# A hybrid decoder layer on eight cores: block 0's mixing between two attention steps, and the first output group chunk by chunk for both halves

### Which function is being tuned?

```python
mod = silu(c) @ w_ada + b_ada
shift, scale, gate = split(mod, 3)
h = rms_norm(x, norm_g) * (1 + scale) + shift
q, k, v, g_attn, u, v_s, g_sgu = split(h @ w_in)
attn = sliding_window_sink_attention(q, k, v, sinks) * silu(g_attn)   # window 128
vn = layer_norm(v_s, ln_g, ln_b)                                      # blocks of 128 tokens
mixed = einsum('gts,bnsgc->bntgc', tril(w_s), vn) + b_s               # "the mixing"
sgu = u * mixed * silu(g_sgu)
y = concatenate([attn, sgu]) @ w_out                                  # 2048 x 2048
x = rms_norm(x + gate * y, final_g)
```

### Which lines change?

VectorE reads out block 0's mixing between attention steps 26 and 27 instead of after both. TensorE's first output group no longer finishes its first bank before it begins the second: it goes through chunks 0 to 7 for both banks, then 8 to 14 for both, then 15 for both, with its waits for GpSimd's products ahead of chunk 8 and of chunk 15. The small work beside the chunks stays with the first bank. All other groups stay as they are.

```diff
@@ VectorE, projection groups @@
             for g in range(GA0, OUT0):
                 for k in steps(g, False):
-                    attend(k)
+                    if g not in MIX_AT or STEP_POS[k][1] <= 4:
+                        attend(k)
                 if g in MIX_AT:
                     mix_add(g)
+                    for k in steps(g, False):
+                        if STEP_POS[k][1] > 4:
+                            attend(k)
@@ TensorE, output groups @@
                 g = OUT0 + j
                 begin(g)
                 e.wait_ge(dve_at, 13 + b if b < 4 else 25 + b)
-                for t in range(2):
-                    w = tile("w%d" % (2 * h + t))
-                    for kc in range(16):
-                        if t == 0 and kc == 8:
-                            e.wait_ge(pool_mix, b + 1)
-                        if t == 0 and b == 0 and kc == 15:
-                            e.wait_ge(pool_ml, 1)
-                        m = mm(bank(2 * pr(g) + t), aT[:, kc, sl(b)], w[:, kc], kc == 0, kc == 15)
-                        if t == 0 and kc < 15:
-                            beside(g, kc)
-                    m.then_inc(pe_o, 1)
+                if j == 0:
+
+                    for k0, k1 in ((0, 8), (8, 15), (15, 16)):
+                        if k0 == 8:
+                            e.wait_ge(pool_mix, 1)
+                        if k0 == 15:
+                            e.wait_ge(pool_ml, 1)
+                        for t in range(2):
+                            w = tile("w%d" % t)
+                            for kc in range(k0, k1):
+                                m = mm(bank(2 * pr(g) + t), aT[:, kc, 0:128], w[:, kc], kc == 0, kc == 15)
+                                if t == 0 and kc < 15:
+                                    beside(g, kc)
+                            if k1 == 16:
+                                m.then_inc(pe_o, 1)
+                else:
+                    for t in range(2):
+                        w = tile("w%d" % (2 * h + t))
+                        for kc in range(16):
+                            if t == 0 and kc == 8:
+                                e.wait_ge(pool_mix, b + 1)
+                            m = mm(bank(2 * pr(g) + t), aT[:, kc, sl(b)], w[:, kc], kc == 0, kc == 15)
+                            if t == 0 and kc < 15:
+                                beside(g, kc)
+                        m.then_inc(pe_o, 1)
                 beside(g, 15)
```

### What does the profiler show before the change?

The page is one execution under the profiler, slowest core; times in us unless marked ns, Lnnn a source line. Parts: engine busy times, 40 slices in busy tenths (PEclk is TensorE's granted clock), DMA queues, the critical chain, the costliest instruction groups (busy, mean ns, idle before and its releaser), DMA issues.

```text
span 594.8 us, 8763 instructions; the slowest of 8 cores (590.7 to 594.8 us)
## 1 busy us (share of the span) xinstructions
PE 517.4 (87%) x2976; PEld 246.6 (41%) x2976; DVE 255.4 (43%) x491; ACT 184.5 (31%) x532; POOL 128.9 (22%) x142
## 2 busy tenths in 40 slices
PE   0345677799999989997999999999997999999992
PEld 0332533344444446743444444444443444444441
DVE  1353211110011135133554655666767555755553
ACT  0556100100101124044554424344555244211121
POOL 5121010100000003001010020220001343577672
PEclk9999577799999989999999999999999899999997
DMA  8999999999979949999995745799562950463313
GB/s 223 224 259 234 157 156 147 164 150 164 152 102 192 142 64 147 164 155 156 156 165 79 103 62 81 91 133 168 88 90 69 189 170 1 186 237 143 141 72 141
DMA packets 61566, 85.03 MB, mean 143 GB/s; under 512 B 1274, under 2 KB 57682, under 8 KB 58196
## 3 DMA queue, kind: packets, MB, share of 16 engines
q0 software_dynamic: 55728, 55.58, 67.6%
q1 hardware_dynamic: 4612, 28.33, 13.6%
q10 hardware_dynamic: 1184, 0.57, 0.5%
HBM read 131.66 MB, written 8.39 MB: 235 GB/s over the span
## 4 chain that ended last, share of the span: by engine, by line
PE 70%; DMA 12%; DVE 6%; issue 4%; ACT 3%; POOL 2%; DVEq 0%; ACTq 0%; another core or an unknown queue 0%; POOLq 0%; SPq 0%
PE pp L779 68%; DMA ring<-w_ada 7%; DMA aT<-x 4%; DMA hTa<-ln_g 2%; PE pp L873 1%; ACT sb_P L508 1%; ACT vn L443 1%; DVE aT L556 1%; DVE pp L656 1%; POOL hTa L421 1%; DVE hTa L559 1%; DVE sb_lnst L725 1%; DVE mrow L559 1%; PE pp L800 1%; DVE sb_nmax L664 1%
## 5 line engine op out<-in xcount | busy, mean ns | idle before, releaser
L779 PE MATMUL pp<-hTa,ring 128*128 128x512 bf16 (+1 forms) x816 | 186.8, 387 | 5.8 <-DVE hTa L556 5.8
L779 PEld LDWEIGHTS pp<-hTa,ring 128*128 128x128 bf16 x816 | 78.6, 100 | 105.8 <-issue 23.6
L779 PE MATMUL pp<-ring,aT 128*128 128x512 bf16 x512 | 115.7, 385 | 5.6 <-DVE mrow L559 5.6
L779 PEld LDWEIGHTS pp<-ring,aT 128*128 128x128 bf16 x512 | 49.8, 99 | 65.9 <-issue 10.2
L499 ACT ACTIVATE sb_P<-sb_P,sb_rden 128x128 bf16<-128x128 bf16 x128 | 40.9, 390 | 97.9 <-DVE sb_rden L671 97.9
L779 PE MATMUL pp<-ring,hTa 128*128 128x512 bf16 (+1 forms) x400 | 65.7, 322 | 0.0
L508 ACT ACTIVATE sb_P<-pp,sb_nmax 128x129 bf16<-128x129 f32 x128 | 45.4, 370 | 32.1 <-DVE sb_nmax L664 32.1
L421 POOL TENSOR_TENSOR hTa<-hTa 128x512 f32<-128x512 f32 x31 | 50.9, 1658 | 13.8 <-DVE hTa L550 11.0
L779 PEld LDWEIGHTS pp<-ring,hTa 128*128 128x128 bf16 x400 | 32.5, 98 | 31.1 <-issue 3.5
L544 ACT ACTIVATE cacta<-hTa 128x512 bf16<-128x512 f32 x32 | 20.2, 631 | 63.8 <-POOL hTa L421 61.3
L800 PE MATMUL pp<-sb_ident,aT 128*128 128x128 bf16 x144 | 16.0, 299 | 25.5 <-DVE aT L556 25.5
(11 more groups left out here) (117 smaller groups left out, 480.4 us busy)
## 6 DMA issues: line engine op xcount, KB each, us to landing
ring<-w_ada POOLq DMA_DIRECT2D x10, 2048.0 KB, 41.7
ring<-w_in POOLq DMA_DIRECT2D x8, 2048.0 KB, 34.8
aT<-x SPq DMA_DIRECT2D x9, 1024.0 KB, 11.3
ring<-w_out POOLq DMA_DIRECT2D x4, 2048.0 KB, 20.7
hTa<-x SPq DMA_DIRECT2D x8, 1024.0 KB, 5.0
y<-hTa SPq DMA_DIRECT2D x7, 1024.0 KB, 4.3
vn<-w_ada POOLq DMA_DIRECT2D x2, 2048.0 KB, 40.5
aT<-w_in POOLq DMA_DIRECT2D x1, 2048.0 KB, 51.3
```

The lines of the kernel that those rows point to most:

```text
L779: return e.matmul(out, lhsT=lhs, rhs=rhs, start=start, stop=stop)
```

### How long did it take before?

| | |
|---|---|
| median of 3 runs | 596.38 us (594.57 to 596.43) |
| profiled execution | 596.36 us, span of its slowest core 594.8 us |
| busy: TensorE, VectorE, ScalarE, GpSimd | 517.4, 255.4, 184.5, 128.9 us |
| spans of the eight cores | 590.7 to 594.8 us |
| mean granted TensorE clock, by core | 0.934 to 0.960 |
| block 0's mixing matmuls on TensorE | 449.05 to 449.66 us |
| TensorE in 440 to 454 us | busy all of it |
| TensorE in 454 to 460 us | 1.61 us busy |
| GpSimd issues the load of w3 | at 456.06 us, for 1.14 us |

### What was expected?

TensorE was taken to set the time where the change acts. Gains of 4.39 and 2.9 us against 1, 0.2 and 1.2 us were summed to 4.6 us less, the tail losing some tenths: 592.0 us, from 589.8 to 595.0.

### Faster or slower?

New time over old: 0.9896, so faster.

The kernel after takes 590.43 us against 596.4 us, a ratio of 0.9896 (95% interval 0.9876 to 0.9917): 6.2 us less, 5.0 to 7.4 by the interval. One of its four executions took 660.73 us, with the cores of one die at a lower granted clock (0.83 to 0.87); the ratio goes by the other three. The profiled execution took 590.14 us, its slowest core 588.6 us; the cores need 584.7 to 588.6 us, where they needed 590.7 to 594.8.

What follows compares the result with a forecast made beforehand.

Steps and rivals of the forecast that it cites:

- the tail: After the summed 4.6 us saving: the tail may lose some tenths of it.
- The main cause: Before the first output group: VectorE mixes right after step 26, so TensorE's 4.39 us stop goes.
- The clock's share: First output group's 13 matmuls after the stop: with the high clock held, 0.22 us each less, 2.9 us more saved.
- What comes back: New waits: 1 us for block 1's mixing bank, 0.2 us at chunk 8, 1.2 us at the next group.
- Waiting for the bank of block 1's mixing: TensorE wants the bank near 460.4, but the gate product ends near 461.2: 1 us of new waiting.
- GpSimd's product for chunk 8: First output group: GpSimd's 1.88 us product ends near 459.1, just when chunk 8 is wanted: 0.2 us.
- The next group: Block 1's mixing follows closer on VectorE and GpSimd: an estimated 1.2 us lost at the next group.
- The last chunk: First output group: the last chunk, ready near 463.3 as before, costs nothing any more.
- The way to the other side: Waits on VectorE and GpSimd stop TensorE, the clock falls later, w3 and the x block hold the rest: 597 us.

### Why was the prediction right?

The forecast was 592.0 us, 4.4 less than before (a sum of 4.6 less some tenths for the tail), with a range of 589.8 to 595.0; 590.43 us were measured, 6.0 us less by the medians. The main cause was named rightly, the costs that come back were put too high. The terms as written also do not give their sum: 4.39 + 2.9 - 1 - 0.2 - 1.2 is 4.9, not 4.6.

**The main cause: TensorE no longer waits for VectorE before the first output group, and so keeps its full clock.** Of the 5.98 us saved between block 0's mixing matmuls and block 2's, the earlier start gives 4.48, the clock 2.88, and new waits take 1.38. Before, TensorE stood for 4.39 us while VectorE went through the second attention step and only then read out block 0's mixing. With the mixing taken between the two steps the group starts 4.48 us sooner: 6.36 us after block 0's mixing matmuls (455.47 - 449.11) instead of 10.84 (459.89 - 449.05).

**The clock's share was right: 2.9 us forecast, 2.88 measured.** The argument was that 13 matmuls ran at 0.44 us instead of 0.22 because of the idle time before them; they gave 2.70, and the 8 mixing matmuls behind them, which the forecast had left out, another 0.18. Before, it took 5.50 us from the start of the output group to block 1's mixing, where 13 matmuls at the full rate take 2.8 (0.2156 us each: 19 take 4.26 us, of which the last one's full length is 0.38); the mixing itself took 0.62 instead of 0.44. Together 2.88 us. That the idle time is the reason is shown by a kernel that left the wait as long as before and only gave TensorE 24 unused matmuls to do in it: granted clock 1.00 instead of 0.71, 2.70 us less from block 0's mixing to block 2's. That kernel took 595.91 us against 597.49, 1.5 us less (0.7 to 2.3); two cores of the kernel before had lost only 1.1 to 1.3 us to the clock, so that 2.3 are the mean over the cores, and what made the rest of the difference is open.

In the slow stretch the matmuls' weight loads start 0.43 us apart (460.27, 460.70, 461.12), at full rate the matmuls take 0.2156 us each. The Trainium skill's page "TensorE: Matmul & The Clock Gate" (Part 1, What's actually happening) says that the clock is throttled by default and that activity releases it; its section "Wait — 56ns, not 53.3ns?" gives 426.7 and 215.7 ns for 512 columns in the two states, and the trace agrees with both figures.

**What comes back was put at 2.4 us and is 1.38.** The bill from block 0's mixing to block 2's closes on the slowest cores: 4.48 + 2.88 - 1.38 = 5.98 us, as measured (24.96 - 18.98).
- Waiting for the bank of block 1's mixing was put at 1 us. It costs 0.51: five matmuls before it take 1.59 us instead of 1.08. TensorE was ready for it about when forecast (461.03 - 0.51 = 460.52, forecast 460.4), but the gate product, which frees the bank, ended at 460.88 and not at 461.2: the second attention step ran only 0.4 us later on VectorE (its last instruction starts at 457.50 instead of 457.05), not 0.7.
- GpSimd's product for chunk 8 was put at 0.2 us and costs 0.52 (16 matmuls take 3.97 us to the next one instead of 3.45). The profile shows an idle time of 0.35, for it counts the last matmul before a stop at its full 0.38 us, where the next could have followed after 0.2156.
- The next group was put at 1.2 us and costs 0.35, at its chunk 8 alone. This is the step that failed most, and the forecast gives no working for it. An attention step stands between the two groups on TensorE, 1 us long; the mixing is read out by 464.54, and the group starts at 464.94 with no idle time before it.
- The last chunk costs nothing, as forecast: its product is ready at 462.85, and in the joint order 30 matmuls and both stops come before its two matmuls, with which the group ends at 464.01.

**The joint chunks are worth 2.5 us, and only together with the other edit.** With VectorE's new order alone the kernel took 595.07 us against 597.49, 2.9 us less (1.9 to 3.9); from block 0's mixing to block 2's it needed 21.44 us, where the whole change needs 18.98 and the kernel before 24.96. TensorE then reaches chunk 8 after 8 matmuls instead of 16 and stops for 1.93 us, and again for 0.92 at chunk 15. With the joint chunks alone the kernel took 597.61 us against 597.49: in a group that starts 4.4 us late the products are there in time anyway. The prediction priced the two edits together, with chunk 8 wanted behind 16 matmuls, and not the second by itself.

**The way to the other side did not come about.** The prediction named one way to 597 us: several stops would make the clock fall again, and the load of the weight tile w3 and of the block of x behind it would hold the rest at its old times. The clock is 1.00 from 447 to 480 us on every core of the kernel after, and from block 0's mixing to the end of the last multiplication the kernel after takes 135.81 us where the slowest core before took 141.83: all 6.0 us are kept. The tenths set aside for the tail were not lost.

### What carries over to other kernels?

When one engine's stop is ended by another engine's program order, look first at what that engine did between having its input and starting: here the mixing matmuls were done at 449.66 us and VectorE took them up at 457.38, after two attention steps, of which TensorE needs the second one's result only behind the first output group (at 463.94 in the kernel after). Price the matmuls after a long stop as well as the stop. Once a consumer starts earlier, it runs into the producers of its later inputs, so order its work such that everything which needs no late input comes first: that second edit, the chunk order, is worth nothing until the first is made, and 2.5 us after it.

### What was unexpected in the hardware?

The fall of the clock did not cost every core the same. After the same 4.39 us stop cores 0, 2, 3, 4, 6 and 7 of the kernel before took 5.71 us for the 13 matmuls, cores 1 and 5 took 4.44 and 4.26. Timeline and windows of core 5:

```profile
457.57 4.26 PE L779 MATMUL pp<-ring,aT 128*128 128x512 bf16 x13 [4.39 <-DVE mrow L559]
```

```profile
454.00:460.00 6.00, 2.43 (x6) 0.90 (x7) 5.90 (x14) 2.42 (x9) 2.75 (x2) 0.73 0.66 220
460.00:470.00 10.00, 10.00 (x60) 4.72 (x59) 6.16 (x18) 1.76 (x7) 5.00 (x4) 0.99 1.06 182
```

Core 7, whose first output group starts at nearly the same time (457.45), has 0.70 and 0.84 there: its clock fell as on core 5 and stayed down longer. With the joint chunks alone four cores lost the larger amount and four the smaller. In contrast, stops of 1.93, 0.47 and 0.92 us, close behind each other, left the clock at 1.00 on all eight cores. The Trainium skill's page "TensorE: Matmul & The Clock Gate" (Part 1, What's actually happening) says that the window in which the chip looks at TensorE's activity runs freely and is not aligned with the kernel's start; that would give such a spread between cores, but no run here tests it.

GpSimd's issue of one load also delays what stands behind it. In its program the load of w3 stands ahead of its product for block 0. With VectorE's new order alone the mixing was read out by 457.01 us, but GpSimd waited for TensorE until 458.02, issued the load for 1.14 us and began its product at 459.18:

```profile
458.02 1.14 POOL L327 DMA_DIRECT2D ring<-w_out  x1 [32.26 <-PE pp L783]
459.18 1.89 POOL L395 TENSOR_TENSOR aT<-mrow,aT 128x896 bf16<-128x896 f32 x1
```

TensorE's 1.93 us stop at chunk 8 waits for this product. The kernel after has the same order: the mixing is read out by 455.11 us, the load is issued at 456.13 and the product begins at 457.29, which leaves the 0.52 us at chunk 8. What a different order on GpSimd would bring was not tried.
